# Decoder block with product-key experts: route products through wide one-hots, a stage of 8 KB rows, and key search on the scores themselves

### Which function is being tuned?

```python
qv = (hb @ w_q).reshape(PEER_BLOCK, PEER_HEADS, PEER_DKEY)
s1 = jnp.einsum('thd,nd->thn', qv[..., :half], subkeys1)
s2 = jnp.einsum('thd,nd->thn', qv[..., half:], subkeys2)
v1, i1 = lax.top_k(s1, PEER_TOPK)
v2, i2 = lax.top_k(s2, PEER_TOPK)
cand_s = (v1[..., :, None] + v2[..., None, :]).reshape(PEER_BLOCK, PEER_HEADS, -1)
cand_i = (i1[..., :, None] * PEER_NKEYS + i2[..., None, :]).reshape(PEER_BLOCK, PEER_HEADS, -1)
top_s, pos = lax.top_k(cand_s, PEER_TOPK)
eidx = jnp.take_along_axis(cand_i, pos, axis=-1)
wts = jax.nn.softmax(top_s.astype(jnp.float32), axis=-1).astype(hb.dtype)
ug = expert_u[eidx]
act = jax.nn.gelu(jnp.einsum('thkd,td->thk', ug, hb))
vg = expert_v[eidx]
return jnp.einsum('thk,thkd->td', wts * act, vg)
```

### What does the change do?

The columns of keys and weights of two groups (`hot_cols`) move from SBUF to PSUM bank 2. Both one-hots of a group are made by one wide comparison each, and a third wide operation multiplies the weights in. Both groups of a pair use the banks 0 and 1 for their products, so a group's matmuls wait until the group before it is staged. The routes lie in DRAM by token block, partition, key and token, so that a store writes 16 keys x 128 tokens of a partition as 8 KB in one piece, and a load reads three pieces of 512 bytes a partition where it read one of 1,536. The key search reads the scores in place of a copy, and its loop over six heads is unrolled.

```diff
--- before.py
+++ after.py
@@ -231,7 +231,6 @@
         stat = place("stat", [P, NS, 6])
         mv = place("mv", [P, NS, 2])
         n_v, n_s, n_y, n_t = (place(f"n_{n}", [P, NS]) for n in "vsyt")
-        hot_cols = place("hot_cols", [P, 3, 2 * GT])
         experts = place("experts", [P, NPAIR], U32)
         expert_u, expert_v = place("expert_u", [P, 2, NG], U32), place("expert_v", [P, 2, 2], U32)
         place = placer(R[6] + 24 * KB, R[6] + 32 * KB)
@@ -253,8 +252,9 @@
         iota = tab[:, NT - P:NT]
 
         acts_dram = nc.dram_tensor("acts_dram", [TILES, P, TD], F32, kind="Internal").ap()
-        routes_dram = nc.dram_tensor("routes_dram", [TILES, P, TD], F32, kind="Internal").ap()
+        routes_dram = nc.dram_tensor("routes_dram", [ND, P, NKEYS, P], F32, kind="Internal").ap()
         ps = ctx.enter_context(nc.psum_tensor("ps", [P, 8, NC], F32))
+        hot_cols = ps[:, 2, 0:3 * 2 * GT].rearrange("p (c t) -> p c t", c=3)
         last_banks = ps[:, 6:8].rearrange("p a n -> p (a n)")
         h2_kept, yacc = last_banks, last_banks
 
@@ -414,7 +414,8 @@
                 if not first:
                     sp.wait_ge(wt_ready, m - (RAW - 1))
                 sp.dma_start(acts_in[:, j], acts_dram[m]).then_inc(weighted_in[j], 16)
-                sp.dma_start(routes_in[:, j], routes_dram[m]).then_inc(weighted_in[j], 16)
+                sp.dma_start(routes_in[:, j].rearrange("p (b t) -> p b t", b=ND),
+                             routes_dram[:, :, bass.ds(m, 1)].rearrange("b p o t -> p b (o t)")).then_inc(weighted_in[j], 16)
 
             for j in range(RAW):
                 load_tile(v_view, j, j, TILES + j)
@@ -748,7 +749,7 @@
                 act.wait_ge(routes_ready, g + 1)
                 for q in range(2):
                     dst = stage[:, :, bass.ds(at_token + q * GT // 2, GT // 2)]
-                    ins = act.activation(dst, ps[:, 2 * slot + q].rearrange("p (t k) -> p k t", k=NKEYS), ACT.Copy)
+                    ins = act.activation(dst, ps[:, q].rearrange("p (t k) -> p k t", k=NKEYS), ACT.Copy)
                 ins.then_inc(routes_staged, 1)
 
             for n in range(2):
@@ -782,8 +783,7 @@
                         for q in range(PIECES // (TB - GB)):
                             keys = bass.ds(i * (RAW * NKEYS // (TB - GB)) + (j - GB) * NKEYS // (TB - GB)
                                            + q * NKEYS // PIECES, NKEYS // PIECES)
-                            act.dma_start(routes_dram[keys, :, bass.ds(b * P, P)].rearrange("a p t -> p a t"),
-                                          stage[:, keys]).then_inc(stage_written, 16)
+                            act.dma_start(routes_dram[bass.ds(b, 1), :, keys].rearrange("o p a t -> p (o a) t"), stage[:, keys]).then_inc(stage_written, 16)
 
             routes_block(0, first=True)
             with act.Fori(1, ND) as b:
@@ -961,11 +961,11 @@
             def routes_group(g, slot, first=False):
 
                 pe.wait_ge(hot_ready, g + 1)
-                if not first:
-                    pe.wait_ge(routes_staged, g - 1)
+                if not first or g:
+                    pe.wait_ge(routes_staged, g)
                 for t in range(GT):
-                    mm = pe.matmul(ps[:, 2 * slot + t * 2 // GT, t % (GT // 2) * P:(t % (GT // 2) + 1) * P],
-                                   hot[:, slot, t, 0], hot[:, slot, t, 1], start=True, stop=True)
+                    mm = pe.matmul(ps[:, t * 2 // GT, t % (GT // 2) * P:(t % (GT // 2) + 1) * P],
+                                   hot[:, slot, t, K2], hot[:, slot, t, K1], start=True, stop=True)
                 mm.then_inc(routes_ready, 1)
 
             for n in range(2):
@@ -1241,12 +1241,14 @@
 
             def topk(h):
                 wait_apart(dve, scores_copied, h * 2 + 2, sumsq)
-                st.inc(dve.tensor_copy(work.rearrange("p a b n -> p a (b n)"), scores[:, bass.ds(h * 2, 2), :]))
+
+                def found_in(a, b):
+                    return scores[:, h * 2 + a, b * NKEYS:(b + 1) * NKEYS]
+
+                each(lambda a, b: st.inc(dve.max(vals[:, a, b, 0:8], found_in(a, b))))
                 st.wait_apart()
-                each(lambda a, b: st.inc(dve.max(vals[:, a, b, 0:8], work[:, a, b])))
-                st.wait_apart()
-                each(lambda a, b: st.inc(dve.max_index(idx_u[:, a, b, 0:8], vals[:, a, b, 0:8], work[:, a, b])))
-                each(lambda a, b: st.inc(dve.match_replace(work[:, a, b], vals[:, a, b, 0:8], work[:, a, b], VERY_LOW)))
+                each(lambda a, b: st.inc(dve.max_index(idx_u[:, a, b, 0:8], vals[:, a, b, 0:8], found_in(a, b))))
+                each(lambda a, b: st.inc(dve.match_replace(work[:, a, b], vals[:, a, b, 0:8], found_in(a, b), VERY_LOW)))
                 st.wait_apart()
                 each(lambda a, b: st.inc(dve.max(vals[:, a, b, 8:16], work[:, a, b])))
                 st.wait_apart()
@@ -1306,18 +1308,15 @@
                     wait_apart(dve, g_free[buf * NG + slot], use + 1, sumsq)
                 st.do(dve.tensor_copy(dots[:, bass.ds(r * NG, slots)], dots_now[:, 0:slots]))
 
-            TOPK_STEPS = 1 + 5 * 2 * NB + 1 + 5 * NB + 2 + 3 + 2 + 2 + 2
             topk(0)
             topk(1)
             dve.wait_ge(h2_copied, 1)
             for buf in range(2):
                 row_dots(buf, buf, 0)
-            with dve.Fori(2, PEER_HEADS) as h:
-                st.loop(h - 2, TOPK_STEPS + 2)
+            for h in range(2, PEER_HEADS):
                 topk(h)
                 for buf in range(2):
                     row_dots(h * 2 + (buf - 2), buf, h - 1)
-            st.end(PEER_HEADS - 2)
 
             st.wait()
             dve.engine_nop().then_inc(exp_in, 1)
@@ -1329,6 +1328,7 @@
                               ALU.mult).then_inc(pairs_ready, 1)
             for buf in range(2):
                 row_dots(EARLY - 2 + buf, buf, EARLY // 2 - 1)
+            dve.wait_ge(scores_copied, 4 * N_WQ)
             dve.wait_ge(pairs_turned, 1)
             for i in range(3):
                 st.inc(dve.tensor_copy(pairsT[:, i], ps[:, i, 0:TD]))
@@ -1336,16 +1336,17 @@
 
 
             def hot_group(g, slot, first=False):
+
                 if not first:
                     dve.wait_ge(routes_ready, g - 1)
-                wide = [P, GT, NKEYS]
-                dve.tensor_tensor(hot[:, slot, :, 0], iota.unsqueeze(1).broadcast_to(wide),
-                                  hot_cols[:, K2, slot * GT:(slot + 1) * GT].unsqueeze(2).broadcast_to(wide), ALU.is_equal)
-                for t in range(GT):
-                    col = slice(slot * GT + t, slot * GT + t + 1)
-                    ins = dve.tensor_scalar(hot[:, slot, t, 1], iota, hot_cols[:, K1, col], hot_cols[:, WT, col],
-                                            ALU.is_equal, ALU.mult)
-                ins.then_inc(hot_ready, 1)
+                wide, group = [P, GT, NKEYS], slice(slot * GT, (slot + 1) * GT)
+                iota_wide = iota.unsqueeze(1).broadcast_to(wide)
+                for key in (K1, K2):
+                    st.inc(dve.tensor_tensor(hot[:, slot, :, key], iota_wide,
+                                             hot_cols[:, key, group].unsqueeze(2).broadcast_to(wide), ALU.is_equal))
+                st.wait_apart()
+                dve.tensor_tensor(hot[:, slot, :, K1], hot[:, slot, :, K1],
+                                  hot_cols[:, WT, group].unsqueeze(2).broadcast_to(wide), ALU.mult).then_inc(hot_ready, 1)
 
             st.do(dve.tensor_copy(hot_cols, pairsT[:, :, 0:2 * GT]))
             for slot in range(2):
@@ -1369,7 +1370,7 @@
                     row_dots(EARLY, 0, EARLY // 2)
                     hot_pair(2)
                 with dve.Fori(1 if b == 0 else 0, PAIRS_B // 2 - last_pair) as i:
-                    st.loop(i - (b == 0), 4)
+                    st.loop(i - (b == 0), 4 + 4 * 2)
                     row_dots(i * 2 + (base - 1), 1, i + (base // 2 - 1))
                     hot_pair(i * 2 + (b * PAIRS_B + 1))
                     row_dots(i * 2 + base, 0, i + base // 2)
```

### What does the profiler show before the change?

One profiled execution on the slowest core, in us unless ns is written; L12 is line 12 of the kernel. 1 busy time (PEld: TensorE's weight loads), 2 busy tenths in 40 slices (PEclk: granted clock), 3 DMA queues, 4 the chain that ended last, 5 costly groups with the idle time before them and its releaser, 6 DMA issues.

```text
span 2159.8 us, 29220 instructions
## 1 busy us (share of the span) xinstructions
PE 1788.6 (83%) x8699; PEld 1571.2 (73%) x8699; DVE 1565.5 (72%) x2702; ACT 635.5 (29%) x865; POOL 1079.8 (50%) x556
## 2 busy tenths in 40 slices
PE   1795770599788799998888878878969999999995
PEld 0684650487567688998888878878958888888884
DVE  4879499400564494999988977979718888888887
ACT  1232120132512223333233323314313333333332
POOL 1447569654123234776666556546423444444442
PEclk9798895799899799999899989989979999999998
DMA  7561210131212124786667688696598999999995
GB/s 300 195 240 42 78 58 0 58 97 59 78 69 78 43 81 155 223 280 211 219 222 221 194 279 283 204 337 219 180 329 304 352 357 351 350 357 359 347 354 179
DMA packets 323325, 450.26 MB, mean 208 GB/s; under 512 B 16694, under 2 KB 246326, under 8 KB 320216
## 3 DMA queue, kind: packets, MB, share of 16 engines
q1 hardware_dynamic: 234928, 285.79, 38.3%
q0 software_dynamic: 36864, 134.23, 18.9%
q10 hardware_dynamic: 51498, 29.82, 4.5%
HBM read 397.35 MB, written 52.43 MB: 208 GB/s over the span
## 4 chain that ended last, share of the span: by engine, by line
PE 45%; DVE 23%; issue 17%; POOL 9%; DMA 2%; ACT 2%; ACTq 1%; DVEq 1%; POOLq 0%
PE ps L822 14%; PE ps L823 14%; PE ps L824 14%; POOL w_lo L451 8%; DVE hot L1346 5%; DVE gathered L1303 3%; DVE hot L1342 2%; DVE dots L1307 1%; PE ps L967 1%; PE ps L915 1%; ACTq L785 1%; POOL gathered L487 1%; PE ps L937 1%; DMA ada_w<-in_w_ada 1%; POOL tile_lo L480 1%
## 5 line engine op out<-in xcount | busy, mean ns | idle before, releaser
L451 POOL TENSOR_TENSOR w_lo<-w_raw,w_hi 128x2048 fp32r<-128x2048 f32 x44 | 350.3, 7965 | 426.3 <-ACT w_hi L605 426.3
L730 ACT ACTIVATE tile_hi<-tile_raw 128x1024 fp32r<-128x1024 f32 x256 | 271.4, 1061 | 783.8 <-PE ps L824 701.0
L822 PE MATMUL ps<-hT_hi,tile_hi 128*128 128x384 f32 x1024 | 362.3, 354 | 62.6 <-POOL tile_lo L480 61.8
L480 POOL TENSOR_TENSOR tile_lo<-tile_raw,tile_hi 128x1024 fp32r<-128x1024 f32 x128 | 308.7, 2413 | 208.6 <-ACT tile_hi L730 208.1
L487 POOL DMA_INDIRECT gathered<-in_peer_v,expert_v x128 | 223.1, 1743 | 292.2 <-DVE ps L1422 260.6
L823 PE MATMUL ps<-hT_lo,tile_hi 128*128 128x384 f32 x1024 | 354.0, 346 | 0.0
L824 PE MATMUL ps<-hT_hi,tile_lo 128*128 128x384 f32 x1024 | 353.3, 345 | 0.0
L822 PE MATMUL ps<-tile_hi,wt_hi 128*128 128x512 f32 x768 | 299.6, 390 | 11.9 <-DVE wt_lo L1403 11.9
L822 PE MATMUL ps<-w_hi,hT_hi 128*128 128x512 f32 x448 | 179.9, 402 | 147.1 <-POOL w_lo L451 132.8
L823 PE MATMUL ps<-tile_lo,wt_hi 128*128 128x512 f32 x768 | 299.3, 390 | 0.0
L824 PE MATMUL ps<-tile_hi,wt_lo 128*128 128x512 f32 x768 | 299.2, 390 | 0.0
(11 more groups left out here) (193 smaller groups left out, 2907.4 us busy)
## 6 DMA issues: line engine op xcount, KB each, us to landing
tile_raw<-in_peer_uT SPq DMA_DIRECT2D x128, 512.0 KB, 4.8
tile_raw<-in_peer_v SPq DMA_DIRECT2D x128, 512.0 KB, 6.6
w_raw<-in_w_in SPq DMA_DIRECT2D x28, 1024.0 KB, 5.2
ada_w<-in_w_ada SPq DMA_DIRECT2D x24, 1024.0 KB, 4.9
acts_dram<-acts SPq DMA_DIRECT2D x128, 192.0 KB, 3.7
routes_dram<-stage ACTq DMA_DIRECT2D x24, 1024.0 KB, 13.1
acts_in<-acts_dram SPq DMA_DIRECT2D x128, 192.0 KB, 5.4
routes_in<-routes_dram SPq DMA_DIRECT2D x128, 192.0 KB, 6.3
```

The costliest lines, as they stand in the source:

```text
L451: pool.tensor_tensor(w_lo[:, half], w_raw[:, half], w_hi[:, half].bitcast(F32), ALU.subtract).then_inc(w_low, 1)
L480: pool.tensor_tensor(by_k(tile_lo[:, raw % 2]), tile_raw[raw], by_k(tile_hi[:, raw % 2].bitcast(F32)), ALU.subtract).then_inc(tile_low, 1)
L730: act.activation(by_k(tile_hi[:, raw % 2]), tile_raw[raw], ACT.Copy).then_inc(tile_high, 1)
L822: pe.matmul(dst, sh, mh, start=start, stop=False)
```

### How fast was the old version?

| what | value |
|---|---|
| median of 3 runs | 2162.14 us (2160.43 to 2168.38) |
| the profiled execution, its own time / its span | 2161.6 / 2159.8 us |
| TensorE, VectorE, ScalarE, GpSimd busy | 1788.6, 1565.5, 635.5, 1079.8 us |
| granted TensorE clock, mean of the span | 0.918 of full speed |
| HBM read / written | 397.35 / 52.43 MB |

### What was expected?

Where routes are built, VectorE was taken to bound the pairs of groups and the store each block's end. The terms summed as 2162 - 42 - 18 - 6 + 6 = 2102 us; the forecast was 2100 us, 2060 to 2135.

### Did it help?

The edit saved 3.1% of the run time.

| what | before | after |
|---|---|---|
| median | 2165.02 us | 2098.44 us |
| lowest to highest of 4 runs | 2160.43 to 2168.38 | 2092.38 to 2103.53 |
| the profiled execution's span | 2159.8 us | 2090.5 us |
| granted TensorE clock, mean of the span | 0.918 | 0.929 |

The ratio is 0.9693, with a 95% interval of 0.9656 to 0.973: the change takes 66.6 us away.

The account below looks back on a forecast made before the run.

Parts of the forecast that it names:

- the groups of one-hots: Where routes are built: each of 48 groups costs VectorE 1.25 us less, 60 us in all, of which 42 us count.
- the stores: At block ends: rows of 8 KB issue in far less than 4.6 us; 6 us a block, 18 us gained.
- the key search: Six copies of 1.0 us and the loop's cost leave; with TensorE busy 249 of 270 us, 6 of about 10 us count.
- the loads of the routes: Route reads shrink from 1,536 to 512 bytes a piece where the DMA is full; 6 us lost.
- The single pair of product banks: In the groups: sharing one pair costs nothing, as staging takes 2.2 us beside a tile's matmuls of over 4.
- Staging: In the groups: said to take 2.2 us, beside a tile's matmuls of over 4 us.
- Eight narrow operations: In a VectorE group: 8 x 453 ns plus 1.40 us become three wide operations at 1.21 us and a short wait, 3.75 us.
- The transfer estimate: Route loads: 25 MB at 302 GB/s rather than 351 is 12 us more transfer.
- The way to the other side: Small reads slow each of 128 value tiles by 0.6 us, 77 us against 66 gained, ending at 2173 us; slower: chance 0.06.

### Why the prediction came out right, and where its terms did not

The prediction was 2100 us, 2060 to 2135; measured were 2098.4 us. Its terms were -42 for the groups of one-hots, -18 for the stores, -6 for the key search and +6 for the loads of the routes.

**The main cause**, behind some 40 of the measured 66.6 us, is that VectorE's work on the one-hots is no longer held up by GpSimd's subtractions on expert tiles, with which it used to share access to SBUF. By the times that they take undisturbed (1.21 and 2.13 us a group) the one-hots of before would have cost VectorE 161 us, an estimate; they cost 241.1, and so some 80 us were this waiting. The new ones cost 171.4 us, and not one of them is stretched. The rest of the 66.6 us comes from the key search (15 us when changed alone) and from the layout of the routes (10.5 us alone). With the wide one-hots alone (columns in PSUM) the kernel took 2125.3 us, 40 us less than before. With the whole change but the columns in SBUF it took 2150.8 us, 52 us more than with them in PSUM. With the whole change, PSUM included, but the narrow operations in place of the wide ones it took 2143.5 us, 45 us more. And with the columns in SBUF, but seven eighths of GpSimd's subtractions left out, the groups of each block came back from 110 to 112 us to 93 to 94.

Each step in turn:

- *VectorE sets the pace of the groups, TensorE comes close to being the bound after, and of 60 us saved on VectorE 42 count.* Right in mechanism and nearly in size. VectorE's one-hots cost 241.1 us and now 175.8, waits included, 65 us less. Before, too, most groups of the first block followed each other after 5.95 us, but three came after 11.2, 12.6 and 11.7 us, and TensorE waited 33.2 us in all for one-hots. Now every step within it takes 5.94 to 5.97 us, sixteen groups 92 to 94 us in every block, TensorE waits 1.4 us for one-hots and is busy 95.6 of 97 us, and the three blocks together give 35.0 us, with 4.6 us more ahead of the first group.
- *The single pair of product banks costs nothing.* Right: with the wide one-hots alone the block ends took 45.3 and 44.6 us, against 45.1 and 46.5 before. Staging was misread: the two copies of a group take 1.09 us together, not 2.2.
- *Eight narrow operations cost 3.6 us, a wide one 1.21.* Both figures held, but the prediction didn't say why the first was so large, and that was luck. Left alone, the eight narrow operations take 2.13 us, less than the 2.44 of the two wide ones that replace them. The 3.6 us is an average over groups that met GpSimd and groups that didn't. The first two lines are from the kernel before while GpSimd subtracts, the third is from a time in which GpSimd is idle:

```profile
1229.01 4.32 DVE L1346 TENSOR_SCALAR hot<-tab,hot_cols 128x128 f32<-128x128 f32 x8
1229.64 2.47 POOL L480 TENSOR_TENSOR tile_lo<-tile_raw,tile_hi 128x1024 fp32r<-128x1024 f32 x1 [3.46 <-ACT tile_hi L730]
...
1250.99 2.13 DVE L1346 TENSOR_SCALAR hot<-tab,hot_cols 128x128 f32<-128x128 f32 x8
```

  The price of 1.21 us came from the dot product, which reads PSUM. Had it been taken from a wide operation that reads SBUF alone (the comparison of before, mean 1.40 us, or those of the key search, 1.6 to 2.4 us), three of them would have come to 4.2 us or more, and with the columns in SBUF the run shows 4.8 (232.2 us over 48 groups).
- *Stores: the issue time goes, but the transfers stay, 18 us.* Right in mechanism and in sum, not in its split of 6 us a block: the issue fell from 4.59 to 0.35 us, the first two ends gave 16.4 us, and the third end with everything behind it 2.0. With the layout alone the kernel gained only 10.5 us, since about 8 came back in the groups after an end; in the changed kernel, where VectorE is no longer the slower one, they didn't.
- *Key search: of about 10 us saved on VectorE only 6 count, because TensorE is busy 249 of 270 us.* This is the step that failed. The stretch became 13.7 us shorter, more than the whole 10, and the key search changed alone gave 15 us. TensorE's busy time was no bound: it rose to 255 of 270 us. What ends the stretch is VectorE's last head. TensorE wasn't ahead of it all the time: GpSimd, which makes the low parts that TensorE multiplies (each expert tile minus its rounded copy), waited 17.6 us for heads that VectorE hadn't found yet, and 12.8 us after. Such waits in turn are the likely reason that VectorE's saving passed through whole; no run isolated them. VectorE's own work is stretched by GpSimd in this stretch too: with seven eighths of GpSimd's subtractions left out (and the columns in SBUF) it took 253.2 us in place of 277.0. The saving was also larger than counted: putting the copy of the scores back lengthened the stretch by 7.7 us in one profile, where 6.0 were reckoned, and the unrolled loop accounts for the other 6 (by profiles only; the times are too close to show it).
- *Loads: 12 us more transfer, 6 of them lost.* The transfer estimate was right and the loss wasn't. The queue of the loads took 63.8% of a stretch of 470 us for 105.2 MB, and takes 66.5% for 105.3 MB, 12.7 us more. The value tiles took as long as before (517.2 and 516.6 us from the first to the last product of activations and routes), for TensorE is busy all of that time. The way to the other side, 0.6 us more on each value tile, didn't come. The Trainium skill, page DMA: Bandwidth & Descriptors, section Specifications, gives 512 bytes as the least size for line rate; by that rule the small loads should cost little, and the trace agrees, with 337 GB/s after and 351 before on that queue, 4% less.

The close total is better than its terms. They sum to 60 us; in the two profiles the stages sum to 71.7, with the key search 8 us and the loads 6 us better than counted and the groups some 2 us worse (35.0 and 4.6 against 42). Between the medians lie 66.6 us: the profiled execution after was the fastest of its four, 6 us below their median, and how that falls on the stages isn't known.

### What carries over to other kernels?

When an operation's mean is well above its minimum, find out what runs on the other engine at that time before the operation is rewritten: here the place of one small operand was worth 52 us, and the form of the operation, with that operand in PSUM, 45. Take the price of a new operation from one with the same kinds of operands under the same neighbours. And the busy share of the busiest engine isn't a bound in a stretch where the engines wait for each other by turns; there a saving on the one behind can pass through whole.

### What did the runs show of the hardware?

- VectorE and GpSimd hold each other up through SBUF. A wide VectorE operation with two SBUF inputs lasts 1.21 us or up to 3.97, a narrow one with one SBUF tensor 0.33 or up to 3.02, and GpSimd's subtraction 2.33 or up to 3.42. With one of the two inputs in PSUM no wide operation of 144 went above 1.223 us. The Trainium skill, page SBUF — State Buffer, section Who interferes with whom, says that VectorE and GpSimd share one pair of ports as an exclusive lock, which VectorE needs for a second SBUF input or for a two-port mode of one source. That agrees with all three cases; which mode the narrow operation runs in, no profile here shows. And when seven eighths of GpSimd's subtractions were left out, wide operations with two SBUF inputs fell from means of 1.53 and 1.86 us to 1.30 and 1.29.
- Scalars in PSUM don't change this for the narrow operation: its maximum was 2.51 us and its mean 0.53, the same as with scalars in SBUF.
- A store of 1 MB held ScalarE's queue for 4.59 us (median) as 2,048 pieces of 512 bytes a time, and for 0.35 us as 128 pieces of 8 KB. The landing time changed less, from 13.1 to 11.7 us.
- TensorE's clock fell after its waits. In the first block's groups the granted clock was 0.91 where it waited for VectorE, and 1.00 where it did not. Two groups of the kernel before show the levels, in the stretches of their matmuls: the first at 2.4 GHz, the second at 1.2 GHz after a wait of 3.75 us for a one-hot; its matmuls took 3.78 us in place of 1.95. In each row the last three numbers are the granted clock, the DMA share and GB/s. So the late one-hot cost its wait and at least 1.8 us more.

```profile
1240.20:1242.10 1.90, 1.90 (x18) 1.90 (x18) 1.85 (x4) 1.44 (x2) 1.52 (x2) 1.00 0.12 47
1250.10:1253.80 3.70, 3.70 (x17) 3.70 (x18) 3.70 (x10) 0.00 (x0) 0.00 (x0) 0.50 0.54 158
```
